# A weight ring of 21 homes: the extra home goes to piece 76 in place of 79, and the second weight piece is loaded in two halves

### Which function is being tuned?

```python
def swiglu(h, w_gate, w_up, w_down):
    return (jax.nn.silu(h @ w_gate) * (h @ w_up)) @ w_down

# x is (1, 512, 1024) float32; d_ff 2816; gating width 2048
for i in range(2):
    g = norm_g[i]
    x = x + 0.5 * rms_norm(swiglu(rms_norm(x, g[0]), ...), g[1])
    hn = rms_norm(x, g[2])
    m = sgu_mixer(hn, ...) if i % 2 == 0 else conv_mixer(hn, ...)
    x = x + rms_norm(m, g[3])
    x = x + 0.5 * rms_norm(swiglu(rms_norm(x, g[4]), ...), g[5])
```

### Which lines change?

The extra home is given to piece 76 instead of piece 79. By that the homes of pieces 76 to 79 and 97 to 100 shift: piece 76 now follows piece 53 (before: 56), 77 follows 56 (57), 78 follows 57 (58), 79 follows 58 (53), and 97 follows 76 (79). All others are as before. Piece 1 is loaded in two transfers of half a piece, each with its own signal, and the rest of x behind them as before.

```diff
 RING = 20
-X_REST_AFTER = 1
...
-EXTRA = (JOINS, 79, 97, 115, 134, 158)
+EXTRA = (JOINS, 76, 97, 115, 134, 158)
...
+        second_loaded = [sem(f"second_loaded{half}") for half in range(2)]
...
         def loaded(piece):

             n = PLACE[piece]
-            return raw_loaded[HOME[n]], 16 * (LOADS[n] - (HOME[n] == 0))
+            return raw_loaded[HOME[n]], 16 * (LOADS[n] - (HOME[n] < 2))
...
             for j in range(1, SLABS):
                 load_slab(j)
-            for n in range(1, len(PIECES)):
+            for half in range(2):
+                at = slice(half * 2 * WIDE, (half + 1) * 2 * WIDE)
+                sp.dma_start(w_raw[:, 1, at], weights[weight_row(PIECES[1])][:, at]).then_inc(second_loaded[half], 16)
+            load_x(2)
+            for n in range(2, len(PIECES)):
...
-                if n == X_REST_AFTER:
-                    load_x(2)
...
                     if PLACE[piece] == 0:
                         pe.wait_ge(slab_loaded[j], 16)
+                    elif PLACE[piece] == 1:
+                        if j % 2 == 0:
+                            pe.wait_ge(second_loaded[j // 2], 16)
                     elif j == 0:
                         pe.wait_ge(*loaded(piece))
```

### Where does the old version spend its time?

How to read it: one execution, slowest core, us unless ns; L and a number is a source line. 1 busy time by engine, 2 the same in 40 slices (tenths; PEclk the granted TensorE clock), 3 DMA queues, 4 the chain that set the end, 5 groups by cost and what they waited for, 6 DMA issues and landing times. The chain is left out here.

```text
span 591.6 us, 15818 instructions; the slowest of 8 cores (586.5 to 591.6 us)
## 1 busy us (share of the span) xinstructions
PE 560.9 (95%) x7396; PEld 274.8 (46%) x7396; DVE 122.5 (21%) x285; ACT 78.1 (13%) x169; POOL 38.8 (7%) x72
## 2 busy tenths in 40 slices
PE   6999999999999999999999999999998998999764
PEld 3444432542323324655334575556786444443442
DVE  0000030120005113323211104111105285411102
ACT  1211010010001102130100100100100154410100
POOL 1300000000003220001200001100002100110000
PEclk8999999999999999999999999999999999999898
DMA  8999999679997697999799999999999999999993
GB/s 210 323 327 329 337 333 335 162 206 330 336 336 240 190 296 269 292 306 325 238 303 335 343 335 337 337 305 335 340 339 339 335 314 342 320 338 337 344 322 126
DMA packets 32370, 179.60 MB, mean 304 GB/s; under 512 B 9264, under 2 KB 10032, under 8 KB 11056
## 3 DMA queue, kind: packets, MB, share of 16 engines
q1 hardware_dynamic: 32160, 178.54, 92.1%
q10 hardware_dynamic: 144, 0.05, 0.0%
HBM read 178.31 MB, written 0.26 MB: 302 GB/s over the span
## 5 line engine op out<-in xcount | busy, mean ns | idle before, releaser
L1230 PE MATMUL bank<-w_raw,xs 128*32 128x384 f32 (+3 forms) x2944 | 249.5, 494 | 9.8 <-DMA w_raw<-weights 6.5
L1230 PEld LDWEIGHTS bank<-w_raw,xs 128*32 128x32 f32 x2944 | 105.6, 110 | 137.5 <-issue 117.2
L1283 PE MATMUL bank<-w_raw,h_fm 128*32 128x256 f32 x1280 | 71.6, 379 | 6.4 <-DMA w_raw<-weights 6.4
L1283 PEld LDWEIGHTS bank<-w_raw,h_fm 128*32 128x32 f32 x1280 | 53.3, 110 | 23.5 <-issue 9.5
L1094 PE MATMUL bank<-w_raw,xs 128*32 128x512 f32 x512 | 59.2, 605 | 3.6 <-DMA w_raw<-weights 3.6
L1118 PE MATMUL bank<-w_raw,h_all 128*32 128x512 f32 x528 | 57.0, 592 | 0.0
L769 DVE SCALAR_TENSOR_TENSOR h<-bank,pre_inv,gate 128x256 f32<-128x256 f32 (+1 forms) x39 | 17.9, 460 | 171.8 <-ACT gate L654 171.7
L654 ACT ACTIVATE gate<-bank,pre_inv 128x256 f32<-128x256 f32 (+1 forms) x45 | 20.7, 459 | 205.3 <-PE bank L1230 185.1
L601 POOL TENSOR_TENSOR sq<-x_fm 128x256 f32<-128x256 f32 (+2 forms) x13 | 12.6, 969 | 453.0 <-DVE x_fm L883 285.2
L1118 PEld LDWEIGHTS bank<-w_raw,h_all 128*32 128x32 f32 x528 | 17.1, 110 | 38.6 <-issue 38.5
L1094 PEld LDWEIGHTS bank<-w_raw,xs 128*32 128x32 f32 x512 | 16.6, 110 | 38.1 <-issue 32.8
(11 more groups left out here) (149 smaller groups left out, 296.0 us busy)
## 6 DMA issues: line engine op xcount, KB each, us to landing
w_raw<-weights SPq DMA_DIRECT2D x160, 1024.0 KB, 30.3
w_extra<-weights SPq DMA_DIRECT2D x6, 1024.0 KB, 26.2
w_raw<-weights SPq DMA_DIRECT2D x4, 256.0 KB, 8.0
w_raw<-weights SPq DMA_DIRECT2D x2, 512.0 KB, 30.5
x_fm<-x_in SPq DMA_DIRECT2D x2, 192.0 KB, 4.8
x_fm<-x_in SPq DMA_DIRECT2D x1, 384.0 KB, 13.0
mix_a<-spatial SPq DMA_DIRECT2D x1, 384.0 KB, 4.1
sgu_gain<-sgu_gain_shift SPq DMA_DIRECT2D x4, 64.0 KB, 2.8
```

The source lines that it names most:

```text
L1230: ins = pe.matmul(to[strip(g), wide].rearrange("p (s a c) -> p s a c", s=many, c=BAND), xs[:, k, tokens(band)], rhs, start=(k == 0 and fir ...
L1283: ins = pe.matmul(sums(phase, band)[strip(g), 0:Y_WIDE].rearrange("p (m c) -> p m c", c=BAND), out_operand(q, kt, band), blocks[:, :, g, : ...
```

### What were the times without the change?

| what | value |
|---|---|
| time, median of 3 runs | 591.91 us (590.73 to 620.57) |
| the profiled execution's own time | 593.35 us |
| its span, slowest core (5); all cores | 591.6 us; 586.5 to 591.6 us |
| busy: TensorE, VectorE, ScalarE, GpSimd | 95%, 21%, 13%, 7% of the span |
| TensorE waiting for weights, line 1230 / 1283 / 1094 | 6.5 / 6.4 / 3.6 us |
| line 1204, products of 256 columns (2 records each) | 21.5 us over 384 records |
| DMA | 179.60 MB, mean 304 GB/s |
| weight pieces: from issue to landing, median | 30.3 us |

### Did it help?

Run time stayed within half a per cent, down by 0.45%.

The kernel after takes 589.15 us (median), the kernel before 592.80 us beside it. Some executions of either run with the clock of some cores lowered and are slower (here 5 of 11 before and 3 of 11 after, at 615 us and more), and the medians hold them while every ratio leaves them out. The ratio is 0.9955, with a 95% interval of 0.994 to 0.997. That is 2.7 us of 591.9 (1.8 to 3.6). Forecast were 588.9 us and 3.0 us.

What follows compares the result with a forecast made beforehand. The prediction took the DMA queue to bound the kernel from about 300 us: 591.9 - 3.0 for one more piece queued ahead of the hole = 588.9 us, with nothing for the halves or the split; range 586.6 to 592.2 us.

Steps and rivals of the forecast that it cites:

- main step: Where the third sub-layer begins: one more piece, 1.05 MB, queued ahead of the 4.7 us hole moves the end by 3.0 us.
- That the transfers bound the kernel from 300 us on: From about 300 us the DMA queue bounds the kernel, ending in one unbroken stretch of weight transfers, 547.21 to 580.47 us.
- the split of one product of 384 columns into two: Near 330 us, pieces 76 to 78: 48 added products, at most 5.4 us of TensorE time, with slack later.
- The mechanism of the cost: Near 330 us: each of 96 added records costs TensorE no more than the 56 ns of a 256-column record.
- The halves of the second piece: At the start, near 16.41 us: loading that piece in halves brings nothing, as TensorE has no idle time before its products.
- The way to the other side: In 290:350 added products delay releases of homes; the queue runs dry in the convolution stage, losing the head start: 593.5 us.

### Why was the prediction right, and what it missed?

**The main cause, shown.** The prediction's main step was that one more weight piece is queued ahead of a hole of 4.7 us in the transfers near 290 us, where the third sub-layer begins, and that the end comes earlier by that piece's time, since the kernel ends on the transfers. It held. With the extra home alone moved from piece 79 to piece 76 the kernel took 593.2 us against 595.0 (ratio 0.9968, 0.9956 to 0.9981); with the whole change, but piece 77 held back until pieces 57 to 60 are used, as before, it took 595.9 (1.0025); with 76 held back too, 600.3 (1.0083). Each piece on the early side of the norm is worth 0.57 to 0.58%, some 3.4 us, in both steps (good to 0.2 and 0.3%), and the traces show it where it arises: 87.0, 86.2 and 85.4 MB taken by 300 us.

**That the transfers bound the kernel from 300 us on** held. The DMA share is 0.99 to 1.01 in the means of the eight cores from 310 to 560 us, before and after, so the queue never ran dry again. A head start of 1 MB at 300 us was kept to the end: the last stretch of transfers starts at 544.2 instead of 547.2 us and is as long (33.5 and 33.3 us). The Trainium skill, in HBM Reference, Specifications (TRN2), puts the share of a core at about 358 GB/s with both cores of a pair reading; by that rule transfers could hardly be made faster here, only started earlier. This trace lies just below it: 329 to 340 GB/s on core 7 in the stretches between 310 and 560 us.

**The size: 3.0 us forecast, 2.7 measured (1.8 to 3.6).** The net came out right, but one term of the sum did not. The prediction had bounded the split of one product of 384 columns into two, of 128 and 256, at 5.4 us of TensorE time and then counted 0, since TensorE has slack later. That is the step that missed. Two kernels that had the split products and shifted homes but no early piece were slower than the kernel before: with piece 77 held back by 0.25% (0.08 to 0.43), with the extra home given to piece 78 by 0.24% (0.15 to 0.34), some 1.4 us. That the net is so near is then in part luck: the piece must have brought somewhat more than the net, and the 3.4 us of the steps above fit that. Their error of some 1.3 us does not tell 3.4 from the 3.0 forecast. The extra home alone gave 1.9 us in these later runs, and the whole change 2.7 us in the first comparison; the intervals of the two overlap.

**The mechanism of the cost** was also put wrongly. The prediction charged at most 56 ns for each added record; but the products of 128 and 256 columns take 0.65 us where the one of 384 took about as long. What grows is the idle time put down to "issue" behind the dense run of small products. Between 300 and 400 us (mean of eight cores) it was 0.05 us before and 0.7 us after; it was 1.2 and 1.4 us in these two kernels without the early piece, and 4.5 us with the extra home given to piece 77, which makes three products of 128 columns. By its timing it is TensorE waiting for its instructions: all 109 such idle times of the eight profiled kernels ended 1.0 to 1.6 us after the end of a 16 KB transfer of the queue that the profile names "instruction", though the trace does not name the engine that a transfer is for. That this idle time is all of the 1.4 us is argued, not shown: on cores that end on transfers it should be hidden, and where such cores lose their 0.8 us (587.6 to 588.4 us with the extra home given to piece 78) stays open; the shift of the homes of pieces 97 to 100 was not tried by itself.

**The halves of the second piece** bring nothing, as forecast: with the second piece loaded in two halves and nothing else changed the ratio was 1.0004 (0.999 to 1.0018). The reason given, that TensorE has no wait ahead of that piece, rested on one core, and that core reached it last, after a stretch at a granted clock of 0.50; some other cores wait there, 0.2 to 0.6 us before and 0.3 to 0.9 us after.

**The way to the other side** that was named, added products that delay TensorE until the gain is lost, did not come with this change: with it the DMA share stayed full. The 593.5 us put on it had no sum behind it. It came in another form with the extra home given to piece 77: the transfers were 1.0 MB ahead by 300 us, and the time was 596.2 us against 590.8. It did not work through a dry queue in the convolution stage, as the prediction put it, but through TensorE's own end: TensorE had stood still for some 4 us in two halts, near 335 and 342 us, and, on six of the eight cores, ran at a granted clock of 0.81 from 513 to 515 us on. Those six ended on TensorE's products; the two that kept their clock ended on transfers.

### What carries over to other kernels?

In a kernel that ends on its transfers, look for the places where the queue runs dry, and count how many transfers can go out ahead of the wait that dries it: each was worth about its own transfer time here, until TensorE became the last. Assign a spare buffer by whose release it waits for, and choose among equal places the one that does not cut a wide product into narrow ones. Compare starts over all cores before crediting one.

### What did the runs show of the hardware?

- The rate at which TensorE gets instructions is a limit of its own. Behind some 5 us of 128-column products, with the home given to piece 77 (24 matmul and as many load records in 0.66 us) it stood still for 1.5 to 2.6 us, and again for 1.6 to 2.4 us soon after. Such products run at full speed at first, so their rows do not show the cost; it stands in the idle time behind them. The Trainium skill, in Runtime: NRT & Kernel Launch, Instruction fetch mechanics, says that instructions are streamed in by a queue and that the cost of this is "mostly hidden". It was not hidden here: each of the 109 such idle times between 300 and 400 us, over all eight profiled kernels, ended 1.0 to 1.6 us behind the end of a 16 KB transfer on the queue that the profile names "instruction", with the weight queue keeping the DMA engines at a share of 1.00 beside it. Whether the full DMA engines made these transfers late was not tried.
- TensorE's granted clock fell to 0.81 at 511 to 515 us in some pairs of cores, in both kernels profiled on one chip (extra home given to piece 78 and to piece 77), and stayed there to the last 2 to 5 us. On core 4, with the home given to piece 77, it was 1.00 in 512:514 and 0.81 from 516 us on; TensorE had been busy for 8.4 of the 10 us from 500 us and all of 510:514 before it fell. The value stands steadily between the two levels, 2.4 and 1.2 GHz. In the profiled executions of the other six kernels no core held it. The Trainium skill, in TensorE: Matmul & The Clock Gate, Seeing it yourself, describes a peak-current limiter that holds a die at 13/16, 81.2%; the value agrees. It did not take the whole die here: cores 6 and 7 stayed at 1.00 while 4 and 5 had 0.81.
- The two cores of a pair do not lose alike in the hole. By 300 us one core of each pair had 87.0 to 87.5 MB before and the other 85.4 to 85.8. The slower ones, 1, 2, 5 and 6, were also those that ended last (590.4 to 591.6 us, the others 586.5 to 588.8).
